# Output and query products of the 32 sample rows on four column groups of TensorE

### What does this kernel compute?

```python
D_MODEL, SEQ, DEC_BATCH, DEC_SEQ, PAST_LEN = 1024, 1024, 8, 4, 4096
PEER_HEADS, N_KEYS, PEER_TOPK, D_KEY = 8, 128, 16, 128

def mix_out(x, oa, ob, subln_g, lam_init, w_out):
    B, T = x.shape[:2]
    oa = (rms_norm(oa, subln_g) * (1.0 - lam_init)).reshape(B, T, A_WIDTH)
    o = jnp.concatenate([oa, ob.reshape(B, T, B_WIDTH)], axis=-1)
    return x + jnp.einsum('btc,cd->btd', o, w_out)

def peer(x, w_q, sub_keys, u_tab, v_tab):
...
    def block(xb):
        q = jnp.einsum('td,dc->tc', xb, w_q).reshape(PEER_BLOCK, PEER_HEADS, 2, D_KEY // 2)
        s = jnp.einsum('thcd,hcnd->thcn', q, sub_keys, preferred_element_type=jnp.float32)
        v1, i1 = lax.top_k(s[:, :, 0], PEER_TOPK)
        v2, i2 = lax.top_k(s[:, :, 1], PEER_TOPK)
...
        sc, sel = lax.top_k(cand, PEER_TOPK)
        expert = jnp.take_along_axis(cid, sel, axis=-1)
        g = jax.nn.softmax(sc, axis=-1)
        a = jnp.einsum('td,thkd->thk', xb, u_tab[expert], preferred_element_type=jnp.float32)
        coef = (g * jax.nn.gelu(a, approximate=False)).astype(xb.dtype)
        return jnp.einsum('thk,thkd->td', coef, v_tab[expert])
...
def channel(h, norm_g, w_q, sub_keys, u_tab, v_tab):
    B, T, D = h.shape
    y = peer(rms_norm(h, norm_g).reshape(B * T, D), w_q, sub_keys, u_tab, v_tab)
    return h + y.reshape(B, T, D)

# reference(): for the prompt rows hp and for the sample rows hs
        oa = diff_attn_sample(qa, ka, va, cache_a_k[l], cache_a_v[l], page_table, lam)
        ob = dilated_sample(qb, k_ext, v_ext, n_buf)
        hs = mix_out(hs, oa, ob, subln_g[l], lam_init, w_out[l])
        hs = channel(hs, norm2_g[l], peer_wq[l], peer_subkeys[l], peer_u[l], peer_v[l])
```

### What was edited?

For n = N - 1 alone, the contraction of 1024 is cut into four quarters of two slices each. Quarter `part` uses 32 columns of the stationary operand (the 32 sample rows) and writes PSUM partitions 32 part to 32 part + 31, for both halves of 512 output columns: 16 matmuls of 128x512 for each of the two products. ScalarE copies the four partial sums (128x1024) to SBUF in two halves. A product with the selector `fold` (128x32, four identities of 32 under one another) adds the quarters: for the output, two matmuls with `fold` stationary and 512 columns moving; for the query, eight matmuls with a 128x128 block of `parts` stationary and `fold` moving (32 columns), which gives the transposed query directly. Before, the output product of the tile was 16 matmuls of 128x128 by 128x512, and the query product was 64 matmuls with a 128x128 block of w_q stationary and 32 columns moving. The residual of the ninth tile is now taken for 32 partitions.

```diff
--- before.py
+++ after.py
@@ -1060,8 +1060,12 @@
         sel = sb("sel", [P, 8, DQ])
         o_rows = sb("past_o_rows", [P, P])
         o = sb("past_o", [DQ, SEG])
+        parts = sb("parts_of_sums", [P, D])
+        fold = sb("fold_parts", [P, NS])
 
         iota_loaded = sem("iota4_loaded")
+        fold_loaded = sem("fold4_loaded")
+        parts_in_psum, parts_ready = sem("parts_in_psum"), sem("parts_ready")
         m_loaded = sem("m_loaded")
         mb_loaded = [sem(f"mixed_b_loaded{r}") for r in range(2)]
         x_loaded = sem("x4_loaded")
...
+            sp.dma_start(fold[:, :], io["fold"]).then_inc(fold_loaded, 16)
...
@@ -1265,6 +1270,16 @@
                                            start=True, stop=True)
                 ins.then_inc(o_folded, 1)
 
+            def sum_in_parts(rows, weights):
+
+                for c in range(2):
+                    for i in range(2):
+                        for part in range(PACK):
+                            k = part * 2 + i
+                            ins = nc.tensor.matmul(bank[part * NS:(part + 1) * NS, 2 + c, :], rows[:, k, 0:NS],
+                                                   weights[:, k, c * 512:(c + 1) * 512], start=(i == 0), stop=(i == 1))
+                    ins.then_inc(parts_in_psum, 1)
+
             def front(n):
                 pe.wait_ge(m_ready, n + 1)
                 since(pe, s_ready, n * 4 - 2)
@@ -1276,17 +1291,26 @@
                 since(pe, picksT_ready, dense_before(n - 1) if n else 0)
                 if n == 0:
                     pe.wait_ge(w_out_loaded, 16)
-                for k in range(KD):
-                    b = k // 4
-                    of = mT[:, k, :] if b < halves_turned(n) else mTb[n % 2][:, k - 4, :]
-                    if k % 4 == 0 and b < halves_turned(n):
-                        pe.wait_ge(mT_ready, n + b + 1)
-                    elif k % 4 == 0:
-                        pe.wait_ge(mb_loaded[n % 2], 16 * (n // 2 + 1))
+                if n == N - 1:
+                    pe.wait_ge(mT_ready, n + 2)
+                    sum_in_parts(mT, w_out)
+                    pe.wait_ge(fold_loaded, 16)
                     for c in range(2):
-                        ins = nc.tensor.matmul(bank[:, 2 + c, :], of, w_out[:, k, c * 512:(c + 1) * 512],
-                                               start=(k == 0), stop=(k == KD - 1))
-                ins.then_inc(h_in_psum, 1)
+                        pe.wait_ge(parts_ready, c + 1)
+                        ins = nc.tensor.matmul(bank[0:NS, c, :], fold[:, :], parts[:, c * 512:(c + 1) * 512], start=True, stop=True)
+                    ins.then_inc(h_in_psum, 1)
+                else:
+                    for k in range(KD):
+                        b = k // 4
+                        of = mT[:, k, :] if b < halves_turned(n) else mTb[n % 2][:, k - 4, :]
+                        if k % 4 == 0 and b < halves_turned(n):
+                            pe.wait_ge(mT_ready, n + b + 1)
+                        elif k % 4 == 0:
+                            pe.wait_ge(mb_loaded[n % 2], 16 * (n // 2 + 1))
+                        for c in range(2):
+                            ins = nc.tensor.matmul(bank[:, 2 + c, :], of, w_out[:, k, c * 512:(c + 1) * 512],
+                                                   start=(k == 0), stop=(k == KD - 1))
+                    ins.then_inc(h_in_psum, 1)
                 if n < DB:
                     past_values(n)
                 if n + 1 < DB:
@@ -1300,10 +1324,11 @@
                 if n == 0:
                     pe.wait_ge(w_q_loaded, 16)
                 if n == N - 1:
+                    sum_in_parts(x2T, w_q)
+                    pe.wait_ge(parts_ready, 4)
                     for hd in range(PH):
-                        for k in range(KD):
-                            ins = nc.tensor.matmul(bank[:, 2, hd * NS:(hd + 1) * NS], w_q[:, k, hd * P:(hd + 1) * P],
-                                                   x2T[:, k, 0:NS], start=(k == 0), stop=(k == KD - 1))
+                        ins = nc.tensor.matmul(bank[:, 2, hd * NS:(hd + 1) * NS], parts[:, hd * P:(hd + 1) * P], fold[:, :],
+                                               start=True, stop=True)
                     ins.then_inc(q_in_psum, 1)
                     pe.wait_ge(qT_ready, n * 2 + 1)
                     for hd in range(PH):
@@ -1379,6 +1404,13 @@
                 act.wait_ge(oss_ready, n * 4 + 4)
                 nc.scalar.activation(ostd[:, :], oss[:, :], ACT.Sqrt, bias=eps[:, :], scale=1.0 / P).then_inc(ostd_ready, 1)
 
+            def take_parts(product):
+
+                act.wait_ge(h_in_psum, (N - 1) + product)
+                for c in range(2):
+                    act.wait_ge(parts_in_psum, 2 * product + c + 1)
+                    nc.scalar.copy(parts[:, c * 512:(c + 1) * 512], bank[:, 2 + c, :]).then_inc(parts_ready, 1)
+
             def front(n):
                 if n == N - 1:
                     std_mixed(n)
@@ -1390,6 +1422,8 @@
                         nc.scalar.activation(dst, bank[:, b, :], ACT.Copy, scale=subln[:, 0:1]).then_inc(mT_ready, 1)
                     else:
                         nc.scalar.copy(dst, bank[:, b, :]).then_inc(mT_ready, 1)
+                if n == N - 1:
+                    take_parts(0)
                 nc.scalar.activation(sqrt_table[:, :], eps[:, :], ACT.Sqrt)
                 act.wait_ge(h_ready, n + 1)
                 since(act, x2T_in_psum, n * 2)
@@ -1414,6 +1448,7 @@
                 if n + 1 < DB:
                     past_exps(n + 1)
                 if n == N - 1:
+                    take_parts(1)
                     act.wait_ge(q_in_psum, n * 2 + 1)
                     nc.scalar.copy(q_packed, bank[:, 2, 0:PH * NS]).then_inc(qT_ready, 1)
                     act.wait_ge(s_used, n)
@@ -1485,7 +1520,12 @@
                 dve.wait_ge(h_in_psum, n + 1)
                 dve.wait_ge(x_loaded, n * 16 + 16)
                 since(dve, h_rows_stored, n * 16)
-                nc.vector.tensor_tensor(h[:, :], bank[:, 2:4, :].rearrange("p b c -> p (b c)"), x_rows[:, :], ALU.add).then_inc(h_ready, 1)
+                if n == N - 1:
+                    nc.vector.tensor_tensor(h[0:NS, :], bank[0:NS, 0:2, :].rearrange("p b c -> p (b c)"), x_rows[0:NS, :],
+                                            ALU.add).then_inc(h_ready, 1)
+                else:
+                    nc.vector.tensor_tensor(h[:, :], bank[:, 2:4, :].rearrange("p b c -> p (b c)"), x_rows[:, :],
+                                            ALU.add).then_inc(h_ready, 1)
 
             def invert_norm(n):
                 dve.wait_ge(hstd_ready, n + 1)
```

### What did one profiled run look like?

The page is one execution under the profiler, slowest core; times in us unless marked ns, Lnnn a source line. Parts: engine busy times, 40 slices in busy tenths (PEclk is TensorE's granted clock), DMA queues, the critical chain, the costliest instruction groups (busy, mean ns, idle before and its releaser), DMA issues. The chain is left out here.

```text
span 3425.6 us, 57118 instructions
## 1 busy us (share of the span) xinstructions
PE 3079.3 (90%) x20083; PEld 2587.5 (76%) x20083; DVE 2648.1 (77%) x6155; ACT 1193.3 (35%) x2244; POOL 1260.7 (37%) x1184
## 2 busy tenths in 40 slices
PE   6999589898388987675899999999999999999998
PEld 5788345555266665675799998989999999989897
DVE  6545356453079997996798988989898989889898
ACT  5544244554133331796222221313222222313131
POOL 0000123233000000001465656565566656565654
PEclk9999899999699997898899999999999999999999
DMA  4312689997688846278999999999999999999997
GB/s 154 122 66 77 211 315 373 347 351 269 234 301 305 294 154 215 81 215 286 351 350 340 349 347 357 340 362 342 342 353 336 359 348 346 347 347 345 350 349 263
DMA packets 397648, 992.98 MB, mean 290 GB/s; under 512 B 36914, under 2 KB 163763, under 8 KB 394099
## 3 DMA queue, kind: packets, MB, share of 16 engines
q0 software_dynamic: 147040, 595.54, 47.7%
q1 hardware_dynamic: 248034, 383.50, 32.3%
q10 hardware_dynamic: 2368, 11.54, 0.9%
HBM read 911.53 MB, written 146.41 MB: 309 GB/s over the span
## 5 line engine op out<-in xcount | busy, mean ns | idle before, releaser
L1990 PE MATMUL banks<-x_hi,u_hi 128*128 128x320 f32 x2048 | 635.1, 310 | 39.6 <-ACT gelu L2122 30.4
L1990 PE MATMUL banks<-x_lo,u_hi 128*128 128x320 f32 x2048 | 634.8, 310 | 0.0
L1990 PE MATMUL banks<-x_hi,u_lo 128*128 128x320 f32 x2048 | 634.8, 310 | 0.0
L1951 POOL DMA_INDIRECT uv_row<-in_v_rows,expert_tok x384 | 492.3, 1282 | 355.2 <-DVE y_tok_space L2182 245.4
L1951 POOL DMA_INDIRECT uv_row<-in_u_rows,expert_tok x384 | 499.9, 1302 | 319.4 <-DVE dots L2156 219.5
L2182 DVE SCALAR_TENSOR_TENSOR y_tok_space<-uv_row,share,y_tok_space 128x1024 f32<-128x1024 f32 x415 | 533.1, 1285 | 2.5 <-DMA uv_row<-in_v_rows,expert_tok 0.3
L2156 DVE CUSTOM_DVE_ANT_0 uv_row<-uv_row,x_tok 128x1024 f32<-128x1024 f32 x416 | 507.8, 1224 | 0.8 <-issue 0.7
L2007 PE MATMUL banks<-v_hi,coef_hi 128*128 128x512 f32 x1280 | 499.2, 390 | 5.1 <-issue 5.1
L2007 PE MATMUL banks<-v_lo,coef_hi 128*128 128x512 f32 x1280 | 499.0, 390 | 0.0
L2007 PE MATMUL banks<-v_hi,coef_lo 128*128 128x512 f32 x1280 | 498.6, 390 | 0.0
L1990 PEld LDWEIGHTS banks<-x_hi,u_hi 128*128 128x128 f32 x2048 | 386.3, 189 | 41.2 <-issue 30.6
(11 more groups left out here) (255 smaller groups left out, 5191.9 us busy)
## 6 DMA issues: line engine op xcount, KB each, us to landing
keys_ps<-in_cache_k SPq DMA_DIRECT2D x256, 256.0 KB, 7.1
values_ps<-in_cache_v POOLq DMA_DIRECT2D x256, 256.0 KB, 6.2
uv_raw<-in_u SPq DMA_DIRECT2D x128, 512.0 KB, 6.8
uv_raw<-in_v SPq DMA_DIRECT2D x128, 512.0 KB, 6.8
scratch_gates<-stage SPq DMA_DIRECT2D x10, 4096.0 KB, 30.5
gates<-scratch_gates SPq DMA_DIRECT2D x128, 320.0 KB, 6.1
out_win_k_out<-in_state_k POOLq DMA_DIRECT2D x8, 4088.0 KB, 14.3
out_win_v_out<-in_state_v POOLq DMA_DIRECT2D x8, 4088.0 KB, 26.5
```

Of the source, the lines that this page charges most:

```text
L1951: pool.indirect_dma_start(out=rows[n % ROWS][:, :], out_offset=None, in_=io["u_rows" if kind == "u" else "v_rows"], in_offset=bass.Indirec ...
L1990: ins = nc.tensor.matmul(bank[:, c, 0:CH], u[r][a][:, k * P:(k + 1) * P], x2[b][:, k, c * CH:(c + 1) * CH], start=(k == 0 and a == b), sto ...
```

### How long did it take before?

| | before |
|---|---|
| median of 3 runs | 3426.48 us (3424.6 to 3427.77) |
| the profiled execution | 3427.22 us, span 3425.6 us |
| granted TensorE clock, mean of the span | 0.954 |
| TensorE busy | 3079.3 us (90%) |
| VectorE busy | 2648.1 us (77%) |
| ScalarE busy | 1193.3 us (35%) |

### Did it help?

Faster: a run takes 0.59% less time than it did.

| | before | after |
|---|---|---|
| median, 4 runs each | 3425.54 us (3422.32 to 3427.77) | 3405.05 us (3404.56 to 3406.61) |
| the profiled execution | 3427.22 us | 3406.61 us |
| mean granted TensorE clock | 0.954 | 0.959 |

The ratio is 0.9941, with a 95% interval of 0.9928 to 0.9953: faster by 20.5 us, between 16.1 and 24.7 by the interval.

A forecast was written before the change was run, and what follows sets the result against it. VectorE's order was taken to bound the kernel where the change acts, with two ninth-tile waits for TensorE. Gains of 8.2 and 12.0 us sum to 20.2: 3426.5 - 20.2 = 3406.3 us, range 3403.0 to 3411.0.

The forecast's parts named there:

- both waits are on the path and add up: VectorE's ninth-tile waits before the residual add and last selection both set the end; removing 8.2 and 12.0 us gives 20.2.
- the column groups run side by side: In both new products, four groups work together, so 32 records take about a quarter of the old 14.8 us, 3.7.
- The output quarters: Ninth tile's output product: 32 records in 3.7 us at clock near 0.94, bringing the residual add 8.2 us earlier.
- The sum: Output side: quarters end near 1319 us, then half copy 0.6, last selector product 0.9 and hops; add at about 1320.7.
- The named alternative: Output product at half clock: 4.7 us left of the 8.2 us gain at the residual add; no separate chance given.
- The query chain: From add to scores, 22.3 us at clock 0.50: quarters 7.4, selector records 3.4; 12.0 us wait gone, 4 to spare.
- The strongest case against: Both products: column groups run one after another, query quarters 27 us at clock 0.50, kernel about 3433 us; slower given 0.02.

### Why was the prediction right, and which of its terms were off?

**The cause.** VectorE, whose order sets this stage, waited twice for TensorE on the ninth tile: 9.36 us before the residual add and 12.04 us before the last selection, its first step on the ninth tile's scores. The change leaves 2.65 us and nothing, 18.75 us less, and the stage is 18.79 us shorter. With the output product in quarters alone the stage was 6.8 us shorter, with the query product alone 12.4 us. The kernel went from 3425.54 to 3405.05 us, 20.5 us less, where 3406.3 had been forecast, 20.2 less. That the two came so close is in part luck: the stage gave 1.4 us less than forecast, and 1.7 us from outside it made that good. These are not attributed; the interval of the measurement reaches from 16.1 to 24.7 us.

**That both waits are on the path and add up** held. With the output product alone in quarters the second wait kept its length, 12.03 us, since the query chain starts from the add; with the query product alone in quarters the first stayed at 9.19 us and the second was gone.

**That the column groups run side by side** held, and was read rightly from an earlier tile, where 16 records in column groups took 1.73 us together: with the four quarters sent to one group, 32 records took 16.05 us in place of 5.61, and the wait before the add was 13.18 us. The Trainium skill, in TensorEngine Tiling (Array Packing), section Key Properties, says that tiles operate independently, with weight loads and matmuls in parallel; the trace agrees by these two times.

**The output quarters were mis-sized.** The prediction put their 32 records at 3.7 us, at nearly full clock; they took 5.61. It took the clock from a mean of 0.94 over the old product's stretch. TensorE had stood idle 13.3 us before the tile's transposes, and the clock was at 0.50 for most of the quarters; the mean was high because the long product went on for 13 us after the rise. With TensorE kept busy through the idle time, the quarters took 3.64 us at clock 1.00 and the add did not wait. This half gave 6.7 us and not the 8.2 forecast. The sum hid a part of the error. It let the quarters end near 1319 us, which is 4.9 us after the old product's start and 1.2 more than 3.7, without saying why. With both kernels lined up at the tile's transposes the quarters ended near 1320.5, the missing 1.5 us: they also started 0.8 us later than the old product, which did not wait for the second copy of its input. The named alternative, half clock throughout with 4.7 us left, was 2.0 us off on the other side.

**The query chain was mis-sized the other way, at no cost.** The query quarters were put at 7.4 us and the selector product, which adds them up, at 3.4, both at clock 0.50; they took 4.93 and 1.97, as the clock rose 2.7 us into the quarters. The scores came 8.3 us early and not 4. Either way the wait is gone, so the sum kept its 12.0 us.

**What made the old query product slow was missed.** Its 27.52 us, 128 records of 0.215 us, ran at a granted clock of 0.50 from end to end, with TensorE shown as busy all the while, and the prediction took that as given. With the output product alone in quarters it took 27.52 us again. With the old product streaming 128 columns in place of 32, the clock rose and it took 16.83 us: the wait was gone, with 0.05 us to spare, and the kernel took 3413.49 us against 3425.78. In the new form, but in one column group, the product took 15.25 us and left a wait of 1.54. So of the 12.04 us the groups account for at most the last 1.5; the longer streams and the clock that rose under them give the rest. Why the clock stayed at 0.50 under the 32-column product no run shows. The Trainium skill, in TensorE: Matmul & The Clock Gate, section What's actually happening, says that the clock is low by default and activity releases it. The rises under the longer streams agree. The old product does not show a rise in 27.52 us of busy records, so busy time in the profile alone does not tell that the clock will rise.

**The strongest case against**, about 3433 us with the column groups running one after another, did not come to pass, and was wrongly priced too: it put the query quarters at 27 us, at half clock. With all quarters in one group they took 15.25 us, as the clock rose 2.7 us into them, and the kernel took 3418.48 us against 3426.01, still faster.

### What carries over to other kernels?

Look for the engine whose order sets the stage, and add up its waits for the product that is being shortened; a product's gain ends where that wait ends, and here the last 8.3 us of earliness bought nothing. Read the granted clock in slices of 1 us at the start of a short product, not as the mean of a long one. Before a narrow product is rebuilt, look at the clock under it: with 32 moving columns it stayed at half, and streaming 96 columns that nobody reads took away a wait of 12 us. The output product in quarters together with the 128-column query product was not run.

### What did the runs show of the hardware?

- 128 records of float32 matmul with a 128x128 stationary block took 27.52 us with 32 moving columns, at clock 0.50 throughout, and 16.83 us with 128 moving columns, the clock rising from 0.50 to 1.00 after 4.8 us. How long a product ran before the clock rose differed from run to run: 1.7 us under the wide output product of the kernel before, 4.2 us under the same product in the run with 128 query columns, 5.3 us under the query quarters in the run with the clock kept up.
- The clock was still at 1.00 after an idle gap of 1.3 us behind 12.2 us of 128x512 matmuls, and at 0.50 after one of 13.3 us. After the gaps of 4.2 to 4.3 us ahead of the query part's transposes it was at 0.50 in six of the seven kernels' profiled runs and still at 1.00 in that with 128 query columns.
- 32 records of 32 stationary and 512 moving columns took 3.64 us in four column groups at clock 1.00, 5.61 us when most of them ran at 0.50, and 15.25 to 16.05 us in one group, with the rise 2.7 to 4.4 us after the start.
